# The adaLN shift carried through the input projection as two extra columns, with six of its tiles placed ahead of the shift weights

## The diff under test

`h` holds only the scaled rows; the shift stands in two more columns of it (prompt and stream). A tile from the seventh on multiplies those two columns along with its tokens, and whoever reads the tile adds them as a bias. For the first six tiles the two columns come later, as 16 small matmuls a tile, once the shift is known. So the order of the stream is new: four scale units, two input tiles, four scale units, two tiles, four shift units, two tiles, four shift units. The k and v tiles take the places 4 and 5 that were query tiles'. Two units are multiplied as float32 where six were, and which low parts VectorE makes is set anew.

```diff
-    order = [("ada", part, k) for part in (1, 0) for k in range(KD)] + MAIN[:OUTER]
+    scale, shift = ([("ada", part, k) for k in range(KD)] for part in (1, 0))
+    order = scale[:GROUP] + MAIN[0:2] + scale[GROUP:] + MAIN[2:4] + shift[:GROUP] + MAIN[4:OUTER] + shift[GROUP:]
...
-WHOLE = [UNIT[name] for name in (("ada", 1, 0), ("ada", 1, 4), ("ada", 0, 0), ("ada", 0, 2), ("ada", 0, 4), ("ada", 0, 6))]
+WHOLE = [UNIT[name] for name in (("ada", 1, 0), ("ada", 1, 4))]
...
+def freed(u):
+
+    kind, n = STREAM[u][0], STREAM[u][-1]
+    return UNIT["ada", 0, KD - 1] + 0.5 if kind == "in" and n < OUTER else u
+
...
-        s = min(range(SLOTS), key=lambda n: -1 if held[n] is None else held[n])
+        s = min(range(SLOTS), key=lambda n: -1 if held[n] is None else freed(held[n]))
...
-            return (part, k) not in ((1, 6), (0, 3))
+            return (part, k) in ((1, 1), (1, 2), (1, 3), (1, 7), (0, 2), (0, 3), (0, 5), (0, 6), (0, 7))
...
-        return n[0] in (0, 3, 5)
+        return n[0] == 5
...
 SCORE_BANK, AV_BANK, PT_BANK = 4, 6, 7
 CONV_BANK = (3, 5)
-FIRST_RING = (5, 4, 0, 1, 2, 6)
+FIRST_RING = (0, 5, 1, 4, 2, 6, 7)
...
-FIRST_LEAD = 4
+FIRST_LEAD = 2
...
-        h_words = sb("h_words", [P, KD * XC])
+        h_words = sb("h_words", [P, KD * (XC + 2)])
...
+                else:
+                    eng.wait_ge(mm, t + 1)
 
         def wait_raw_and_slot(eng, u):
 
@@ -483,22 +504,22 @@
 
         def in_columns(t):
 
+            end = XC if t < OUTER else XC + 2
             if TILES[t] in (IN[K_TILE], IN[V_TILE]):
-                return slice(0, XC)
-            return slice(G0 if any(t in pair for pair in GLU_TILES) else M0, XC)
+                return slice(0, end)
+            return slice(G0 if any(t in pair for pair in GLU_TILES) else M0, end)
 
         def unit_ahead(t):
 
-            return UNIT[TILES[t]] + min(LEAD, FIRST_LEAD + t)
+            return UNIT[TILES[t]] + min(LEAD, FIRST_LEAD + t) if t >= OUTER else UNIT[TILES[OUTER]] + FIRST_LEAD + t
 
         def ada_columns(part, k0, k1):
             if 2 <= part < 5:
                 return ada_late[:, part - 2, k0:k1, :].rearrange("p k n -> p (k n)")
             if part == 5:
                 return psum[:, ADA_LATE, ADA_COL + 4 * k0:ADA_COL + 4 * k1]
-            n = 4 if part == 1 else 2
-            bank = (SCALE_BANK if part == 1 else SHIFT_BANK)[k0 // n]
-            return psum[:, bank, 4 * (k0 % n):4 * (k0 % n) + 4 * (k1 - k0)]
+            at = 4 * KD * part
+            return psum[:, ADA_EARLY, at + 4 * k0:at + 4 * k1]
 
         def raw_unit(u):
             return raw[:, u // 2 % RAW_PAIRS, u % 2]
@@ -530,7 +551,7 @@
                             wait_low(sp, u)
                 sp.dma_start(raw[:, n % RAW_PAIRS].rearrange("p u k c -> p (u k c)"), w[n, :, :])\
...
+                group = (1 - part) * (KD // GROUP) + k // GROUP if part < 2 else 0
+                if group > 0 and k % GROUP == 0:
+
+                    pe.wait_ge(mod_ready, group)
...
+
+                u, cols = UNIT[TILES[t]], in_columns(t)
+                if k0 == 0:
+                    wait_low(pe, u)
+                for k in range(k0, k1):
+                    pe.wait_ge(h_ready, k + 1)
+                    ins = split_product(tile_out(t, cols.stop - cols.start), u, [k], h, k, cols, k == 0, k == KD - 1)
+                if k1 == KD:
+                    ins.then_inc(mm, 1)
...
-            for k in range(KD):
-                if k == 1:
-                    spread("pre")
-                ada_product(UNIT["ada", 1, k])
-            for k in range(KD):
-                if k % 2 == 0 and k > 0:
-
-                    pe.wait_ge(mod_ready, k // 2)
-                ada_product(UNIT["ada", 0, k])
-            for k in range(KD):
-
-                pe.wait_ge(h_ready, k + 1)
-                first_tiles(range(1), k, k + 1)
+            ada_product(UNIT["ada", 1, 0])
+            spread("pre")
+            ada_products(1, 1, GROUP + 1)
+            for t in (0, 1):
+                first_features(t, 0, GROUP)
+            ada_products(1, GROUP + 1, KD)
+            first_features(2, 0, GROUP)
+            for k in (4, 5):
+                for t in (0, 1):
+                    first_features(t, k, k + 1)
+            first_features(3, 0, GROUP)
+            for k in (6, 7):
+                for t in (0, 1):
+                    first_features(t, k, k + 1)
+            for t in (2, 3):
+                first_features(t, GROUP, KD)
+            ada_products(0, 0, GROUP)
+            first_features(4, 0, KD)
+            ada_products(0, GROUP, GROUP + 2)
+            first_features(5, 0, KD)
+            ada_products(0, GROUP + 2, KD)
+
+            pe.wait_ge(shift_ready, 2)
+            for t in range(OUTER):
+                u, at = UNIT[TILES[t]], IN_BIAS_COL + 4 * t
+                for k in range(KD):
+                    for a in (w_hi, w_lo):
+                        ins = pe.matmul(psum[:, IN_BIAS, at:at + 4], a[:, SLOT[u], k, :], h[:, :, k, XC:XC + 2],
+                                        start=k == 0 and a is w_hi, stop=k == KD - 1 and a is w_lo)
+            ins.then_inc(in_bias_mm, 1)
...
-            for t in range(1, MIX):
+            for t in range(OUTER, MIX):
                 if t == ITEM_TILE:
 
-                    pe.wait_ge(read_act, reads(V_TILE))
+                    pe.wait_ge(read_act, reads(Q_TILE + 3))
...
-                if t == 4:
-
-                    pe.wait_ge(bias_read, 1)
...
-            for g in range(EARLY):
-                high_parts(UNIT["ada", 0, 2 * g + 3] if g < EARLY - 1 else UNIT["in", 0])
-                act.wait_ge(hx_ready, g + 1)
-                act.activation(h[:, 0, 2 * g:2 * g + 2, S0:XC], hx[:, 2 * g:2 * g + 2, S0:XC], ACT.Copy)\
-                   .then_inc(h_hi, 1)
-                for k in (2 * g, 2 * g + 1):
-                    act.activation(h[:, 0, k, 0:S0], hx[:, k, 0:S0], ACT.Identity, bias=mod[:, 0, k, 0:1])\
-                       .then_inc(h_hi, 1)
+            def scaled_high(k0, k1):
+                for k in range(k0, k1):
+                    act.wait_ge(scaled_ready, k + 1)
+                    act.activation(h[:, 0, k, 0:XC], scaled_rows[k], ACT.Copy).then_inc(h_hi, 1)
+
+            high_parts(UNIT["in", 1])
+            scaled_high(0, 2)
+            high_parts(UNIT["ada", 1, 5])
+            scaled_high(2, 4)
+            high_parts(UNIT["in", 3])
+            scaled_high(4, 6)
+            high_parts(UNIT["ada", 0, 0])
+            scaled_high(6, 8)
+            high_parts(UNIT["in", OUTER] + 1)
+            act.wait_ge(in_bias_ready, 1)
...
-                n = XC - in_columns(t).start
+                cols = in_columns(t)
...
+                if t < OUTER:
+                    rows = [in_bias[:, 0 if t in (K_TILE, V_TILE) else 1, t, s:s + 1] for s in range(2)]
+                else:
+
+                    act.activation(act_row[:, t, :], src[:, n:n + 2], ACT.Copy,
+                                   scale=HD ** -0.5 if Q_TILE <= t < Q_TILE + 4 else 0.5).then_inc(act_row_ready, 1)
+                    act.wait_ge(act_row_ready, t - OUTER + 1 - sum(OUTER <= v < t for _, v in GLU_TILES))
+                    rows = [act_row[:, t, s:s + 1] for s in range(2)]
...
-                    act.activation(th[:, :], src[:, 0:n], ACT.Tanh, scale=0.5).then_inc(gate_tanh, 1)
+                    act.activation(th[:, 0:GP], src[:, 0:GP], ACT.Tanh, scale=0.5, bias=rows[0])
+                    act.activation(th[:, GP:GC], src[:, GP:GC], ACT.Tanh, scale=0.5, bias=rows[1])\
+                       .then_inc(gate_tanh, 1)
                     act.wait_ge(gate_tanh, c + 1)
-                    ins = act.activation(th[:, :], th[:, :], ACT.Copy, scale=0.5, bias=0.5)
-                elif t < K_TILE:
+                    halo = TAPS - 1 + HT
+                    act.activation(th[:, 0:halo], th[:, 0:halo], ACT.Identity, scale=keep_half[:, 0:1],
+                                   bias=keep_half[:, 0:1])
+                    ins = act.activation(th[:, halo:GC], th[:, halo:GC], ACT.Copy, scale=0.5, bias=0.5)
...
                     act.activation(q[:, 1:STREAM_ITEM, m, :], src[:, HT:MS].rearrange("p (n t) -> p n t", t=CHUNK),
-                                   ACT.Copy, scale=scale)
...
-                    act.activation(dst[:, :], src[:, 0:KEYS], ACT.Copy)
+                    act.activation(dst[:, :], src[:, 0:KEYS], ACT.Identity, bias=rows[0])
...
-                    ins = act.activation(gates[:, t - GATE_TILE, :], src[:, 0:n], ACT.Tanh, scale=0.5)
+                    act.activation(gates[:, t - GATE_TILE, 0:MS], src[:, 0:MS], ACT.Tanh, scale=0.5, bias=rows[0])
+                    ins = act.activation(gates[:, t - GATE_TILE, MS:MC], src[:, MS:MC], ACT.Tanh, scale=0.5,
+                                         bias=rows[1])
...
+            prompt_bias(1)
...
-            def scaled_rows(half):
-                coefficients((1,), 4 * half, 4 * half + 4)
```

(122 more changed lines are left out.)

20 lines of the change are left out of this document (7 added, 13 removed).

## The computation

```python
mod = jax.nn.silu(c) @ w_ada + b_ada                     # 1024 -> 6 * 1024
sh1, sc1, gt1, sh2, sc2, gt2 = jnp.split(mod, 6, axis=-1)
h = rms_norm(x, g_pre_mix) * (1 + sc1) + sh1
q, k, v, glu_a, glu_b, gate_att, gate_conv = jnp.split(h @ w_in, IN_SPLITS, axis=-1)
glu = glu_a * sigmoid(glu_b)                             # then a causal convolution of 31 taps, LayerNorm, swish
att = window_attention(q, k, v, ...)
merged = sigmoid(gate_att) * (att @ w_o_attn) + sigmoid(gate_conv) * (y_conv @ w_pw)
x = x + gt1 * rms_norm(merged @ w_out)
```

## The kernel as it stood

| | us |
|---|---|
| median of 2 runs | 462.85 (453.22 and 472.47) |
| profiled execution: own time | 454.45 |
| profiled execution: span of the slowest core | 452.7 |
| spans of the 8 cores | 443.5 to 452.7 |
| PE busy in the span | 408.4 (90%) |
| DVE busy | 316.0 (70%) |
| ACT busy | 262.8 (58%) |
| POOL busy | 243.6 (54%) |
| DMA queue of the loads, share of 16 engines | 60.7% |

### Profiler output for the unedited kernel

One profiled execution on the slowest core, in us unless ns is written; L12 is line 12 of the kernel. 1 busy time (PEld: TensorE's weight loads), 2 busy tenths in 40 slices (PEclk: granted clock), 3 DMA queues, 4 the chain that ended last, 5 costly groups with the idle time before them and its releaser, 6 DMA issues.

```text
span 452.7 us, 9535 instructions; the slowest of 8 cores (443.5 to 452.7 us)
## 1 busy us (share of the span) xinstructions
PE 408.4 (90%) x3773; PEld 335.9 (74%) x3773; DVE 316.0 (70%) x732; ACT 262.8 (58%) x555; POOL 243.6 (54%) x117
## 2 busy tenths in 40 slices
PE   5779999799999988969968989999999999996993
PEld 5779687577778876857866758888888888884772
DVE  2786878379988986699758687777777886322205
ACT  2535866675767657935736666777777777443010
POOL 1021599996657995583690348766666444231001
PEclk9999999899999998998978989999999999998895
DMA  7999889996554696576675039466656454047002
GB/s 214 324 289 279 293 258 258 298 271 220 191 182 144 236 278 217 192 245 198 202 232 207 1 130 303 146 203 197 212 201 204 180 190 179 8 181 131 1 1 98
DMA packets 15197, 88.23 MB, mean 195 GB/s; under 512 B 3216, under 2 KB 4496, under 8 KB 4912
## 3 DMA queue, kind: packets, MB, share of 16 engines
q1 hardware_dynamic: 15008, 87.47, 60.7%
q10 hardware_dynamic: 144, 0.14, 0.1%
HBM read 86.14 MB, written 1.54 MB: 194 GB/s over the span
## 4 chain that ended last, share of the span: by engine, by line
PE 49%; DVE 16%; DMA 12%; ACT 9%; POOL 9%; issue 4%; DVEq 0%; SPq 0%; ACTq 0%
PE banks L587 42%; DMA raw<-in_w 10%; POOL w_lo L569 9%; DVE w_lo L1152 5%; ACT w_hi L906 5%; DMA xres<-in_x 2%; PE banks L717 2%; PE banks L644 1%; PE banks L633 1%; ACT h_words L1086 1%; DVE banks L1360 1%; PE banks L607 1%; DVE h_words L1561 1%; PE banks L617 1%; ACT h_words L947 1%
## 5 line engine op out<-in xcount | busy, mean ns | idle before, releaser
L569 POOL TENSOR_TENSOR w_lo<-raw,w_hi 128x1024 bf16<-128x1024 f32 x106 | 240.5, 2292 | 170.4 <-ACT w_hi L906 170.2
L587 PE MATMUL banks<-h_words,w_hi 128*128 128x276 f16 (+3 forms) x1184 | 221.5, 289 | 4.3 <-DVE w_lo L1152 3.1
L906 ACT ACTIVATE w_hi<-raw 128x1024 f16<-128x1024 f32 x148 | 151.6, 1055 | 48.7 <-DMA raw<-in_w 48.6
L587 PE MATMUL banks<-h_words,w_lo 128*128 128x276 f16 (+3 forms) x592 | 170.7, 288 | 0.0
L587 PEld LDWEIGHTS banks<-h_words,w_hi 128*128 128x128 f16 x1184 | 116.1, 100 | 36.0 <-issue 3.0
L1152 DVE TENSOR_TENSOR w_lo<-raw,w_hi 128x1024 bf16<-128x1024 f32 x48 | 72.9, 1529 | 11.8 <-ACT w_hi L906 11.6
L587 PEld LDWEIGHTS banks<-h_words,w_lo 128*128 128x128 bf16 x592 | 58.7, 99 | 15.2
L587 PE MATMUL banks<-shared,w_hi 128*128 128x272 f16 x352 | 63.7, 286 | 4.5 <-DVE w_lo L1152 4.5
L1360 DVE SCALAR_TENSOR_TENSOR banks<-glu,cst,banks 128x304 f32<-128x304 f32 x116 | 53.3, 529 | 0.0
L587 PE MATMUL banks<-shared,w_lo 128*128 128x272 f16 x176 | 50.2, 285 | 0.0
L587 PEld LDWEIGHTS banks<-shared,w_hi 128*128 128x128 f16 x352 | 35.1, 100 | 12.0 <-DVE w_lo L1152 4.8
(11 more groups left out here) (182 smaller groups left out, 498.4 us busy)
## 6 DMA issues: line engine op xcount, KB each, us to landing
raw<-in_w SPq DMA_DIRECT2D x80, 1024.0 KB, 6.9
xres<-in_x SPq DMA_DIRECT2D x2, 800.0 KB, 9.0
out_y<-xres SPq DMA_DIRECT2D x3, 272.0 KB, 2.2
cst<-in_consts SPq DMA_DIRECT2D x1, 485.0 KB, 4.4
out_y<-xres ACTq DMA_DIRECT2D x1, 136.0 KB, 2.0
out_y<-xres SPq DMA_DIRECT2D x1, 136.0 KB, 2.2
bias_s<-merged_words SPq DMA_DIRECT2D x8, 5.0 KB, 7.4
out_kp<-kk SPq DMA_DIRECT2D x1, 64.0 KB, 6.8
```

The lines of the kernel that those rows point to most:

```text
L569: nc.gpsimd.tensor_tensor(w_lo[:, SLOT[u]], raw_unit(u), w_hi[:, SLOT[u]], ALU.subtract)\
L587: ins = pe.matmul(out, a[:, SLOT[u], wk, :], moving[:, xpart, k0 + n, cols], start=start and n == part == 0, stop=stop and n == len(tiles) ...
L906: act.activation(w_hi[:, SLOT[u]], raw_unit(u), ACT.Copy).then_inc(hi_done, 1)
```

## On the chip

New time over old: 1.0124, so slower.

| | before | after |
|---|---|---|
| median, us | 454.13 (10 runs) | 459.52 (11 runs) |
| ratio after / before | | 1.0124, 95% interval 1.0102 to 1.0147 |
| span of the profiled execution, slowest core | 452.7 | 459.4 |
| spans of the 8 cores | 443.5 to 452.7 | 448.0 to 459.4 |
| granted TensorE clock of the cores | 0.956 to 0.97 | 0.94 to 0.954 |

The changed kernel is 1.2% slower; 446 us was forecast. In the experiments further down some cores of most executions, of the kernel before too, were held at a lower clock than their neighbours; where that spoils a whole time, the text compares spans of single cores with a granted clock of at least 0.935, and says so.

The account below looks back on a forecast made before the run. The prediction took the stream to hold the shift, then GpSimd and VectorE's taps to limit the gain: of 13 us head start 7 to 8 remain, 453.2 less 7.5 giving about 446 us, range 437 to 456 us.

Parts of the forecast that it names:

- 7 to 8 of 13 us of head start: Whole kernel: tile 6 starts 13 us earlier, of which 7 to 8 us remain at the end, 453.2 less 7.5 us.
- Tile 6 starts near 53 us, 13 us earlier: Kernel's head: six tiles fill TensorE's wait for the shift, so tile 6 starts near 53 instead of 66.5 us.
- the last shift unit (47 us): Kernel's head: the stream holds the shift; 22 units and the inputs, 13.6 MB at 319 GB/s, take about 47 us.
- The 2.3 us for the 96 small matmuls: Before tile 6: the 96 small matmuls add 2.3 us, at 0.38 us for 16.
- GpSimd comes to tile 6 some 8 us earlier and is the limit from there: From tile 6 on: GpSimd arrives only some 8 us earlier and needs 4.3 us a tile against TensorE's 3.6.
- The taps begin 6 us earlier, and what VectorE gains is all that passes: Convolution: VectorE's taps wait for the bias, start about 6 us earlier, and only VectorE's gain passes the convolution's end.
- The wait of 1.4 us at the convolution's end: End of the convolution: TensorE already waits 1.4 us for VectorE's taps, so VectorE's gain is all that passes.
- The readers' extra small instructions take a little back: Tile reads on ScalarE, which also feeds GpSimd: the extra small instructions cost a little of the gain, no size given.
- The strongest way to the other side: Whole kernel: full loads and GpSimd lose the head start, readers' extra steps delay high parts and taps; 458 us.

## Afterwards

### Why the prediction was wrong

**The main cause.** The forecast let 7 to 8 of 13 us of head start reach the end, and its sum has no term for TensorE waiting on ScalarE's reads of the tiles. That wait is what the head start went into. ScalarE works in program order, and the change gave it a wait and more work exactly where it feeds everybody: it converts weights for GpSimd and VectorE and reads the tiles for TensorE. It stands idle for 7.9 us until the bias of the first six tiles is there at 62.9 us; then it has 24.6 us of high parts and readers without a gap, and the read of the last query tile ends at 87.5 us. TensorE, done with that tile at about 76.5 us, stands still for 10.9 us (2.6 us at this place in the kernel before). Its first scores begin at 87.1 us on average, 2.5 us later than before; tile 10 and the steps behind it add as much again, and the kernel took 459.5 us against 454.1. Three runs carry this, given as mean spans of cores with a granted clock of at least 0.935, on a chip where the changed kernel had 451.9 us and the old one 447.7 (errors of 1.1 to 1.7 us). Without the wait for the bias (the shift of six tiles left out) cores took 445.8 us. With four more high parts made during the wait they took 451.7 us, and with the same and the readers as they were (no shift added) 445.7. On another chip, with the readers alone as they were, the ratio to the old kernel was 1.0040 where the first comparison had 1.0124, with intervals that do not overlap.

**Tile 6 starts near 53 us, 13 us earlier: this failed.** It started at 62.2 us. The sum took the loads as the only limit of the last shift unit (47 us). In the trace the last pair of shift units is there at 50.4 us, because the ring of raw units waits for low parts (from 30 to 52 us the load queue waits 19.4 us for them, where it waited 3.2 before). Their last low part is made at 54.4 us, but TensorE is full from 40 to 58 us, and their products stand behind tile 5 and come at 58.0: the k and v tiles, moved to places 4 and 5, have 400 columns and take 4.09 us each, where the sum has 3.2 for a tile. So 4 us of the 13 were left at that point (5 by the trace of the old kernel, whose tile 6 starts at 67.3 us and not at the 66.5 of the sum). The 2.3 us for the 96 small matmuls was right (2.58).

**GpSimd comes to tile 6 some 8 us earlier and is the limit from there: this failed in its size.** It converted tile 6's unit from 54.1 us, 3.5 us earlier (57.5 before), and then ran dry for lack of high parts: busy 9.7 of the 22 us from 50 to 72 us, where it had been busy 21.8. That high parts cannot be put off was seen when ScalarE read the query tiles earlier in their place: the scores began at 82.9 us, GpSimd fell to 9.2 of 15 us from 85 to 100 us, and the kernel took 474.0 us beside 467.1 of the old one on that chip, 1.5% more.

**The taps begin 6 us earlier, and what VectorE gains is all that passes: this failed twice.** They began 7.7 us later (71.2 against 63.5 us, means of 8 cores). And by itself that is not shown to cost anything: the old kernel with its taps held back by 7 to 8 us took 446.3 us, on cores with a clock of at least 0.935, against 447.7. The wait of 1.4 us at the convolution's end, on which the step rested, was no proof that VectorE had no slack.

**The readers' extra small instructions take a little back: this failed in its size.** Ahead of the read of tile 9 they add 3.7 us to a full queue: from the timelines a query reader takes 1.3 us instead of 0.7, a gate reader 1.4 instead of 0.9, a k or v reader 0.7 instead of 0.6 (4, 2 and 2 of them). Taking all of them away gave 0.8 of the 1.24% back, across chips, and 6.0 us on one chip, where four more high parts stood before the wait in both kernels. A read with a bias from memory takes 94 ns more (473 against 379 ns for the same 256 columns). The Trainium skill (ScalarE: Activation LUTs, What ACT_TABLE_LOAD costs) states about 93 ns for each per-partition pointer operand; the trace agrees.

**The clock was left out of the sum.** The granted clock fell to 0.50, the level of 1.2 GHz, in TensorE's standstill and rose to full again at 94 us; tile 10 took 5.83 us in it. Some stretches of 2 us around it (TensorE busy, clock, DMA share, GB/s):

```profile
78.00:80.00 2.00, 0.00 (x0) 1.00 1.03 285
80.00:82.00 2.00, 0.00 (x0) 0.59 1.00 303
82.00:84.00 2.00, 0.00 (x0) 0.50 1.06 228
...
92.00:94.00 2.00, 2.00 (x10) 0.50 1.04 300
94.00:96.00 2.00, 2.00 (x28) 0.99 0.98 285
```

In the kernel before, with a wait of 2.6 us, the tile behind the first scores took 4.46 us. With matmuls in the standstill the stretch from the scores to the convolution's mean took 82.6 us, on another chip, instead of 83.8; by a rough estimate from the two the clock makes 1.2 us of the loss. The Trainium skill (TensorE: Matmul & The Clock Gate, Part 1: The HAM clock gate) says that the gate passes half of the pulses when TensorE is idle and all when it is active. By that rule tile 10 starts at half rate, and the trace agrees.

**What was near.** The strongest way to the other side, loads and GpSimd so full that the head start is lost, and the readers' steps delaying high parts and taps, was put at 458 us (459.5 measured). In part that is luck: GpSimd was not full but stood without work for 12 of 22 us, and for the taps' delay no cost was found. ScalarE's own wait for the bias stands in no step of the prediction; only the taps were said to wait for it. The readers' steps and the late high parts were rightly named.

**What stays open.** The parts do not add up singly: the ScalarE idle time used for four high parts gave nothing by itself (451.7 us) and, with the plain readers, all of it (445.7 us), where the readers alone had given two thirds on another chip. One reason is in the traces: with those four high parts the bias was ready 3.0 us later, as VectorE's small instructions for it ran into GpSimd's low parts. How the 5 us split between wait and readers was not settled, nor how much of the wait's price goes through GpSimd's 12 us without work. Of the 2.5 us that were lost behind the first scores, the clock makes about 1.2 us by the rough estimate above. The averages of single cores rest on 6 to 20 cores each.

### What to carry to other kernels

Before work is moved ahead of an input that comes late, follow the engine that must consume it: here the products could go first, but their readers waited for the late part, and the in-order engine that reads them was also the one that feeds two others. Price a small instruction on such an engine at its fixed cost (0.17 to 0.28 us for 2 to 16 columns here), and sum its queue up to the read that the next stage waits for. A wait that ends last by a little at a stage's end does not show that the engine behind it is full: holding it back by some us is a cheap test. Work put into an idle gap can slow what the gap was waiting for, so look again at when that is ready.

### What the runs showed of the hardware that was not expected

- ScalarE: the same read of 256 columns takes 379 ns with immediate operands (`Copy`) and 473 ns with the bias from a column (`Identity`); with 64x16 outputs the mean rises from 191 to 280 ns.
- VectorE beside GpSimd: with four more high parts before the wait, VectorE's instructions of 8 and 12 columns that read only SBUF (rounding the shift, its low part, halving the bias) took up to 2.13 us instead of 0.17 when a low part of GpSimd ran beside them. Each of these long ones ended within 0.05 us of the end of that low part. Their neighbours that read a PSUM bank kept to 0.17 us.
- The granted clock fell also without a standstill of that length, on the profiled core of the changed kernel: behind 0.9 us without work and the 96 matmuls of 4 columns (59.7 to 62.2 us) it was 0.82 from 62 to 64 us and 0.50 from 64 to 66 us, with TensorE at work throughout.
